# Bias products of a mixture-of-experts layer in float32r, with the steps between the expert products put in another order

## The edit

- The bias table is held as float32r in two parts, high (rows 0 to 63) and low, the remainder (rows 64 to 127). One product of 128x128 with 512 columns then gives the bias of all 64 slots and both column halves. Before there were two float32 products of 128x64, each of which the profile shows as two matmuls. The raw biases come with eight transfers instead of two; ScalarE makes the high part, VectorE the low part, ahead of the attention's first row maxima and exponentials.
- `pick_bias` is built with one VectorE copy instead of two.
- The gathering for the next expert comes between the gate and up products, and so does the turning of a pair's selection.
- The combining of a pair is split: token block 0 in the first expert of the next pair, block 1 in the second. For that the pair's outputs have two buffers, and the selection of a pair is made in its second expert.

```diff
+    c[:, C_PAIR:C_PAIR + 64] = row % 64 == np.arange(64)[None, :]
...
-        bias_tab = sb("bias_tab", [P, D])
+        bias_raw = sb("bias_raw", [P, 2, 512])
+        bias_tab = nc.alloc_sbuf_tensor_at("bias_tab", [P, 2, 512], F32R, offset=bias_at)
...
-        y_pair = gates[:, 1, 4:8, :].rearrange("p a t -> p (a t)")
+        y_bufs = [gates[:, 1, 4:8, :].rearrange("p a t -> p (a t)"), attn[:, D:2 * D]]
...
-            sp.dma_start(bias_tab[0:E, :], b_gate[0]).then_inc(ld_small, 16)
-            sp.dma_start(bias_tab[E:2 * E, :], b_up[0]).then_inc(ld_small, 16)
+            for part in range(2):
+                for h in range(2):
+                    at = 2 * E * part + E * h
+                    sp.dma_start(bias_raw[at:at + E, 0, :], b_gate[0][:, 512 * h:512 * h + 512]).then_inc(ld_bias, 16)
+                    sp.dma_start(bias_raw[at:at + E, 1, :], b_up[0][:, 512 * h:512 * h + 512]).then_inc(ld_bias, 16)
...
+            act.wait_ge(ld_bias, 16 * 8)
+            act.activation(bias_hi[2 * E:P], bias_raw[2 * E:P], ACT.Copy).then_inc(bias_hi_ready, 1)
+            act.activation(bias_tab[0:2 * E], bias_raw[0:2 * E], ACT.Copy).then_inc(bias_hi_ready, 1)
             act.wait_ge(cols_ready, 2)
+            act.wait_ge(bias_lo_ready, 1)
...
                 if bias:
-                    for h in range(2):
-                        pe.matmul(ps[SLOTS * h:SLOTS * h + SLOTS, bank, :], pick_bias[:, m, :],
-                                  bias_tab[:, 512 * h:512 * h + 512], start=True, stop=False, skip_group_check=True)
+                    if m == 0:
+                        pe.wait_ge(pick_ready, e + 1)
+                    pe.matmul(ps[:, bank, :], pick_bias[:], bias_tab[:, m, :], start=True, stop=False, skip_group_check=True)
+                    if m == 0:
+                        pe.wait_ge(xg_ready, e + 1)
...
-            def gate_and_up(n, again=None):
-                pe.wait_ge(xg_ready, n + 1)
-                product(0, n, G, x_g, again=again)
-                product(1, n, U, x_g, again=again)
...
-            def combine(pairs, slots):
+            def combine(pairs, slots, y_pair, bs=range(NB)):
 
                 pe.wait_ge(sel_t_ready, pairs)
-                for b in range(NB):
+                for b in bs:
...
                     n = i * 2 + side
-                    gate_and_up(n)
+                    product(0, n, G, x_g)
                     if not (last and side):
                         gather(n + 1)
+                    if side == 0 and not first:
+                        turn_selection(i, i * 4)
+                    product(1, n, U, x_g)
...
-                    elif side == 0:
-                        turn_selection(i, i * 4)
-                        combine(i, P)
                     if not (last and side):
                         turn_gathered(n + 1)
-                    else:
+                    if not first:
+                        combine(i, P, y_bufs[(i - 1) % 2], bs=(side,))
+                    if last and side:
                         turn_selection(E // 2, 2 * E, bank=X)
                     turn_activation(n)
...
+            dve.wait_ge(bias_hi_ready, 1)
+            dve.tensor_tensor(bias_tab[2 * E:P], bias_raw[2 * E:P], bias_hi[2 * E:P], ALU.subtract).then_inc(bias_lo_ready, 1)
             row_maxima(0)
...
-                for m in range(2):
-                    dve.tensor_copy(pick_bias[:, m, :], ident[:, bass.ds(e + E * m, 1)].broadcast_to([P, SLOTS]))
+                dve.tensor_copy(pick_bias[:].rearrange("p (h c) -> p h c", c=SLOTS),
+                                pairs_id[:, :, bass.ds(e, 1)].broadcast_to([P, 2, SLOTS])).then_inc(pick_ready, 1)
...
                     n = i * 2 + side
+                    if not (last and side):
+                        select(n + 1, n + 1)
                     gate_part(n)
+                    if side == 1:
+                        if not first:
+                            dve.wait_ge(sel_turned, i)
+                        select_pair(i)
                     dve.wait_ge(pieces_used, n * PIECES + 3)
                     if not (last and side):
                         pick_biases(n + 1)
-                        select(n + 1, n + 1)
-                    if side == 0 and not first:
-                        select_pair(i - 1)
-                    if last and side:
-                        dve.wait_ge(sel_turned, E // 2 - 1)
-                        select_pair(E // 2 - 1)
                     up_part(n)
```

More of the change, by code:

```diff
@@ L64 @@
 QA, KA, QB, KB = 0, 4, 8, 14
-C_ID, C_TRI, C_ONE, C_IOTA, C_EID, C_COS, C_SIN = 0, 128, 256, 384, 448, 449, 481
-N_CONST = 513
+C_ID, C_TRI, C_ONE, C_IOTA, C_EID, C_COS, C_SIN, C_PAIR = 0, 128, 256, 384, 448, 449, 481, 513
+N_CONST = 577
 MASK_A = [(0, 128), (128, 256)]
@@ L144, in layer @@
         mix_t = qk_t[:, 0:8, :]
+        gates_at = nc.sbuf_base + (-nc.sbuf_base) % 32
         gates = sb("gates", [P, 2, KT, SEQ])
         o_t = sb("o_t", [P, 6, SEQ])
+        work_at = nc.sbuf_base + (-nc.sbuf_base) % 32
         work_at = nc.sbuf_base + (-nc.sbuf_base) % 32
@@ L161, in layer @@
         cols = sb("cols", [P, 32])
-        bias_tab = sb("bias_tab", [P, D])
+        bias_at = nc.sbuf_base + (-nc.sbuf_base) % 32
+        bias_raw = sb("bias_raw", [P, 2, 512])
+        bias_tab = nc.alloc_sbuf_tensor_at("bias_tab", [P, 2, 512], F32R, offset=bias_at)
         b_dn = [v_tok[0:E, 1, 768:1280], msk[0:E, D:D + 512]]
@@ L186, in layer @@
         sel = work[:, 0:128].rearrange("p (b c) -> p b c", c=SLOTS)
-        pick_bias = work[:, 128:256].rearrange("p (m c) -> p m c", c=SLOTS)
+        pick_bias = nc.alloc_sbuf_tensor_at("pick_bias", [P, 2 * SLOTS], F32R, offset=work_at + 128 * 4)
+        bias_hi = nc.alloc_sbuf_tensor_at("bias_hi", [P, 2, 512], F32R, offset=gates_at)
         sel_p = work[:, 1536:1792].rearrange("p (b c) -> p b c", c=2 * SLOTS)
@@ L213, in layer @@
         iota = cst[:, C_IOTA:C_IOTA + 64]
+        pairs_id = cst[:, C_PAIR:C_PAIR + 64].rearrange("p (h e) -> p h e", e=E)
         ld_x = [sem(f"ld_x{b}") for b in range(NB)]
@@ L240, in layer @@
         res_ready = sem("res_ready")
-        bias_zero = sem("bias_zero")
+        ld_bias, bias_hi_ready, bias_lo_ready = sem("ld_bias"), sem("bias_hi_ready"), sem("bias_lo_ready")
         logit_done, rt_step = sem("logit_done"), sem("rt_step")
@@ L248, in layer @@
         pieces_used = sem("pieces_used")
+        pick_ready = sem("pick_ready")
         sel_ready, gathered, x_rows_ready = sem("sel_ready"), sem("gathered"), sem("x_rows_ready")
@@ L388, in _ @@
         def _(pool):
-            pool.memset(bias_tab[2 * E:P, :], 0.0).then_inc(bias_zero, 1)
-            pool.wait_ge(bias_zero, 1)
             pool.memset(stat[:, 60:62], -0.5).then_inc(neg_half, 1)
@@ L514, in turned_activation, with item_out @@
                    .then_inc(a_t_ready, 1)
-            def item_out(n, side):
+            def item_out(n, side, y_pair):
                 act.wait_ge(pieces_used, n * PIECES + 6)
@@ L532, in pair @@
                     turned_activation(n)
-                    item_out(n, side)
+                    item_out(n, side, y_bufs[i % 2])
             gathered_out(0)
@@ L549, in _ @@
                     turned_activation(n)
-                    item_out(n, 0)
+                    item_out(n, 0, y_bufs[0])
                     turned_selection(k + (E // 2 + 1))
@@ L776, in _ @@
             out_product(1, 0)
-            pe.wait_ge(ld_small, 16 * 4)
-            pe.wait_ge(bias_zero, 1)
+            pe.wait_ge(ld_small, 16 * 2)
+            pe.wait_ge(bias_hi_ready, 2)
+            pe.wait_ge(bias_lo_ready, 1)
             turn_residual(0, 0)
@@ L912, in _ @@
             pe.wait_ge(y_ready, 2 * E)
-            combine(E // 2, P)
+            combine(E // 2, P, y_bufs[(E // 2 - 1) % 2])
             count = pe.value_load(over_i[0:1, 16:17], min_val=0, max_val=MAX_OVER)
@@ L920, in _ @@
                     turn_gathered(n)
-                    gate_and_up(n, again=k)
+                    product(0, n, G, x_g, again=k)
+                    product(1, n, U, x_g, again=k)
                     turn_activation(n)
@@ L925, in _ @@
                     turn_selection(k + (E // 2 + 1), n * 2 + 2)
-                    combine(k + (E // 2 + 1), SLOTS)
+                    combine(k + (E // 2 + 1), SLOTS, y_bufs[0])
         @block.vector
```

## The program it belongs to

```python
def moe_ffn(h, w_router, b_router, w_gate, b_gate, w_up, b_up, w_down, b_down):
    logits = (xt @ w_router) + b_router
    top_val, top_idx = lax.top_k(logits, TOP_K)          # TOP_K = 4 of N_EXPERTS = 32
    probs = jax.nn.softmax(top_val, axis=-1)
    ...
    def expert_block(args):
        xb, e = args
        g = xb @ w_gate[e] + b_gate[e]
        u = xb @ w_up[e] + b_up[e]
        g = jnp.minimum(g, 7.0)
        u = jnp.clip(u, -7.0, 7.0)
        a = g * jax.nn.sigmoid(1.702 * g) * (u + 1.0)
        return a @ w_down[e] + b_down[e]
    ...
    y = jax.ops.segment_sum(y_rows * row_p[:, None], row_tok, num_segments=T)
```

## The kernel as it stood

| what | value |
|---|---|
| time, median of 3 runs | 1176.71 us (1176.54 to 1179.47) |
| the profiled execution's own time | 1178.41 us |
| its span in the profile | 1176.5 us |
| TensorE busy, matmuls | 1111.0 us, 94% |
| VectorE busy | 304.5 us, 26% |
| ScalarE busy | 199.2 us, 17% |
| read from HBM | 437.29 MB |
| granted TensorE clock, mean | 0.994 of full speed |

### Profiler output for the unedited kernel

The page is one execution under the profiler, slowest core; times in us unless marked ns, Lnnn a source line. Parts: engine busy times, 40 slices in busy tenths (PEclk is TensorE's granted clock), DMA queues, the critical chain, the costliest instruction groups (busy, mean ns, idle before and its releaser), DMA issues.

```text
span 1176.5 us, 12337 instructions
## 1 busy us (share of the span) xinstructions
PE 1111.0 (94%) x5370; PEld 525.3 (45%) x5370; DVE 304.5 (26%) x719; ACT 199.2 (17%) x339; POOL 5.5 (0%) x12
## 2 busy tenths in 40 slices
PE   7999999989999999999999999999999999999996
PEld 5888888533434333333333333333333333333332
DVE  7566666331111111111111111111111111111112
ACT  5345453011011111111111011111111111011111
POOL 1000000000000000000000000000000000000000
PEclk9999999999999999999999999999999999999998
DMA  9644216889999999999999999999999999999992
GB/s 355 231 166 156 106 75 268 343 347 408 427 411 429 429 427 427 427 427 428 427 427 427 428 428 428 427 428 428 428 427 428 427 427 428 427 427 428 428 428 90
DMA packets 44043, 439.16 MB, mean 373 GB/s; under 512 B 3770, under 2 KB 5074, under 8 KB 19412
## 3 DMA queue, kind: packets, MB, share of 16 engines
q1 hardware_dynamic: 43972, 438.35, 89.3%
q10 hardware_dynamic: 16, 0.00, 0.0%
HBM read 437.29 MB, written 1.05 MB: 373 GB/s over the span
## 4 chain that ended last, share of the span: by engine, by line
PE 93%; ACT 3%; issue 2%; DVE 1%; DMA 1%; SPq 0%; POOL 0%; DVEq 0%; POOLq 0%; ACTq 0%
PE ps L835 57%; PE ps L862 5%; PE ps L803 5%; PE ps L827 5%; PE ps L564 4%; PE ps L750 2%; PE ps L602 2%; PE ps L627 2%; PE ps L594 2%; ACT gates L507 2%; PE ps L674 1%; PE ps L675 1%; PE ps L676 1%; PE ps L659 1%; ACT o_t L512 1%
## 5 line engine op out<-in xcount | busy, mean ns | idle before, releaser
L1225 DVE TENSOR_SCALAR gates<-ps 128x512 f32<-128x512 f32 x32 | 22.1, 692 | 485.3 <-PE ps L835 485.3
L835 PE MATMUL ps<-wd,gates 128*64 128x512 f32 x512 | 113.7, 592 | 0.0
L835 PE MATMUL ps<-wg,gates 128*64 128x512 f32 x512 | 113.7, 592 | 0.0
L835 PE MATMUL ps<-wu,o_t 128*64 128x512 f32 x352 | 78.0, 595 | 7.8 <-issue 4.4
L835 PE MATMUL ps<-attn,gates 128*64 128x512 f32 x352 | 79.5, 592 | 0.0
L519 ACT ACTIVATE gates<-ps 64x512 f32<-64x512 f32 x64 | 37.8, 591 | 233.1 <-PE ps L835 232.3
L835 PE MATMUL ps<-wu,gates 128*64 128x512 f32 x320 | 72.3, 592 | 0.0
L835 PEld LDWEIGHTS ps<-wd,gates 128*64 128x64 f32 x512 | 40.1, 137 | 69.8 <-issue 69.8
L835 PEld LDWEIGHTS ps<-wg,gates 128*64 128x64 f32 x512 | 40.1, 137 | 69.8 <-issue 69.8
L862 PE MATMUL ps<-gates,o_t 128*128 128x512 f32 x128 | 59.2, 605 | 10.2 <-ACT o_t L503 8.9
L827 PE MATMUL ps<-bias_tab,work 128*64 128x512 f32 x256 | 66.7, 593 | 0.7 <-DVE gates L1219 0.7
(11 more groups left out here) (169 smaller groups left out, 1276.8 us busy)
## 6 DMA issues: line engine op xcount, KB each, us to landing
wg<-in_w_up_dram SPq DMA_DIRECT2D x22, 2048.0 KB, 22.6
wu<-in_w_down_dram SPq DMA_DIRECT2D x22, 2048.0 KB, 24.7
wd<-in_w_gate_dram SPq DMA_DIRECT2D x22, 2048.0 KB, 22.7
attn<-in_w_gate_dram SPq DMA_DIRECT2D x11, 2048.0 KB, 24.1
slot_wv<-in_w_gate_dram SPq DMA_DIRECT2D x11, 2048.0 KB, 21.0
slot_xh<-in_w_up_dram SPq DMA_DIRECT2D x11, 2048.0 KB, 21.2
attn<-in_w_up_dram SPq DMA_DIRECT2D x11, 2048.0 KB, 21.8
slot_wv<-in_w_down_dram SPq DMA_DIRECT2D x11, 2048.0 KB, 23.3
```

The costliest lines, as they stand in the source:

```text
L835: mm = pe.matmul(ps[SLOTS * h:SLOTS * h + SLOTS, bank, :], lhs[:, k, :], ring[n % RING][:, r, 512 * h:512 * h + 512], start=(k == 0 and no ...
```

## Measured

Change in run time: -0.2%.

| | before | after |
|---|---|---|
| time, median of 10 runs each | 1176.92 us (1176.54 to 1179.47) | 1174.67 us (1173.92 to 1177.43) |
| ratio, 95% interval | | 0.998 (0.9971 to 0.9989) |
| the profiled execution's own time, span | 1178.41, 1176.5 us | 1173.92, 1172.1 us |
| TensorE busy | 1111.0 us | 1095.9 us |
| read from HBM | 437.29 MB | 437.58 MB |

The account below looks back on a forecast made before the run. Transfers, 29.4 us an expert, were taken to bound the kernel once the stock of landed pieces is used up. Against 1176.7 us, 4 plus 3 less 1.5 gave 5.5 us less; it predicted 1171.0 us, range 1166 to 1177.

Parts of the forecast that it names:

- Transfers would bind: Expert stage: six pieces need 29.4 us of transfer per expert, so nearly all time saved on TensorE becomes waiting for weights.
- The slack of the last piece, 4 us: End of the experts: the last piece landed 4.0 us before TensorE used it; those 4 us would be gained.
- A denser stream and an earlier first use, 3 us: First experts: transfers denser than 409 GB/s against 427, first piece used 0.6 us earlier; together 3 us gained, an estimate.
- The start, 1.5 us: Before the attention's first exponentials: two ScalarE copies and one VectorE subtraction cost about 1.5 us, an estimate.
- TensorE's saving, 56 us: Expert stage: bias products at about a quarter of 0.86 us save 41 us; hidden waits add perhaps 15 us.
- The clock, named as the way to a slower end: Final products and tail: idle TensorE gets half clock more often; 1181 us with the start's delay at 4 us; slower: chance 0.08.

## Afterwards

### Why the prediction was right in direction and wrong in size

The forecast was 1171.0 us, 5.7 us faster than before; measured were 1174.67 us, 2.25 us faster (2.57 on a second chip). The time lies in the stated range of 1166 to 1177, the gain is less than half of the forecast. (The forecast's terms, 4 + 3 - 1.5 = 5.5 us, give 1171.2 us; it said 1171.0.)

**The main cause.** The change takes 41 us from TensorE, but the last piece of the expert weights landed only 3.7 us before TensorE came to use it. Once these 3.7 us are used up the transfers set the time, and the rest of the 41 us became waiting for weights. Both halves are measured. With a quarter of the expert bytes left out, the kernel before took 1176.61 us, within 0.4 us of the 1176.99 us of its second profile with all bytes, and the changed one 1135.39 us: 41.2 us is what the change is worth where transfers do not bind. With all bytes, the last piece landed at 1155.0 us in a second profile of the kernel before and at 1154.9 us after the change. TensorE began it at 1158.68 and at 1155.58 us. From there to the end of the execution every profile has 18.3 to 18.4 us (1176.99 - 1158.68, 1173.92 - 1155.58). So between these two executions the gain is 3.1 us: 3.0 us of it is slack, 0.1 a shorter stream.

**Transfers would bind: right.** The forecast's central step was that TensorE's work can shrink, but not the 29.4 us that an expert's six pieces take to transfer, so that nearly all of the saving becomes waiting. The chain of waits after the change is 32% DMA, in a middle of unchanged 427 to 428 GB/s. The Trainium skill, "DMA: Bandwidth & Descriptors", section "Where 436 GB/s comes from", puts the ceiling of the 16 ports at 435 GB/s; the trace's 427 to 428 lies just under it. The same section says that for transfers between HBM and SBUF the HBM side, about 358 GB/s for a core, binds; with one core running, the trace has more than that, and the measurement decides.

**The slack of the last piece, 4 us: right in size, but not all of it to be had.** The forecast counted the whole time for which the last piece lay ready. It was 3.7 to 4.0 us, of which 3.0 to 3.3 were taken. What is left is 0.7 us, because the last wait on the chain is not for the last down piece but for the last up piece (until 1145.07 us); 1.91 us of combining, put there by the new order, the turning, and a down product of 7.10 us come behind it.

**A denser stream and an earlier first use, 3 us: wrong, the term that failed.** The forecast let the stream of transfers grow denser in the first experts, where it moved 409 instead of 427 GB/s, and start earlier. But the last piece landed only 0.1 us earlier than in the second profile of before. TensorE's first gate product, then SyncE's issues of the first and the third reused buffer, first in that second profile of before, then in the profile after:

```profile
244.62 3.60 PE L835 MATMUL ps<-attn,gates 128*64 128x512 f32 x16
...
248.26 0.33 SPq L324 DMA_DIRECT2D attn<-in_w_up_dram  x1
255.99 0.33 SPq L324 DMA_DIRECT2D wg<-in_w_down_dram  x1
```
```profile
244.02 5.06 PE L851 MATMUL ps<-attn,gates 128*64 128x512 f32 x16
...
249.12 0.33 SPq L332 DMA_DIRECT2D attn<-in_w_up_dram  x1
258.28 0.33 SPq L332 DMA_DIRECT2D wg<-in_w_down_dram  x1
```

From the first reissue of a buffer to the last landing passed 906.7 us before (248.26 to 1155.0) and 905.7 after (249.12 to 1154.9): 1.0 us shorter, but it started 0.9 us later. The first profile of before has 908.0 us (247.96 to 1156.0) for the same way, so 1.0 us is less than two executions of one kernel differ by. Two things stood against the term. The first piece was used 0.6 us earlier than in that profile of before, as forecast (0.3 us earlier than in the first), but part of its product ran at half clock, and it took 5.06 us instead of 3.60. In another execution of the changed kernel it took 3.65 us and the first reissue came at 247.96 us, so the change does not bring this delay every time; the profile of the other order alone has it too, with the first reissue at 249.70 us. And the gathering, moved ahead of the up product, lets the up pieces be released later: from the first reissue to the third passed 9.2 us in both profiles of the changed kernel and 9.4 with the other order alone, but 7.7 in both profiles of before and 7.45 with the float32r bias alone in the old order. The stretch from 280 to 300 us stayed at 409 GB/s after the change; with the bias alone it was 421, the last piece landed at 1153.0 us, and the best run took 1172.33 us, against 1173.47 us for the best of twenty runs of the whole change. This fits an order that gives back, at the start of the stream, some of what the shorter bias product brings; how much of the difference comes from there was not isolated. The medians (1177.14 us for the bias alone) do not show it: with the bias alone the six runs over 1176 us have mean clocks of 0.989 to 0.994, the four others 0.993 to 0.996.

**The start, 1.5 us: oversized.** The forecast took off 1.5 us for the splitting of the bias table ahead of the attention. It costs two ScalarE copies of 1.05 and 1.06 us and a VectorE subtraction of 1.22 us, but at the output projection's end the issues were only 0.5 us behind (226.40 against 225.93 us).

**TensorE's saving, 56 us: oversized, without effect.** The forecast had 41 us for the biases and 15 us for waits that the other order hides. A float32r product of 128x128 with 512 columns takes 0.43 us here, not a quarter of 0.86. So the biases give 28 us (64 times 0.43), which leaves some 13 of the measured 41 for the order. It changes nothing at the end as long as transfers bind.

**The clock, named as the way to a slower end: it acts, elsewhere.** The forecast put the danger into the final products: TensorE, idle in every expert, would be granted half the clock more often. What the profiles show is half clock in the first experts, where the transfers wait for buffers to be released. In one execution of the changed kernel the clock was granted at 0.83 from 260 to 280 us and at 0.93 from 280 to 300. The gate product of the second expert took 9.26 us instead of 7.0, though TensorE had not been idle for more than 0.8 us at a time in the first expert, ahead of it. The transfers fell to 362 GB/s, the last up piece landed 3.72 us later than in the other profile, and the execution took 3.71 us longer. Three of the first ten runs took over 1176 us, and the median lies 0.75 us above the profiled execution; that is, by inference from this one profile, most of the rest between 3.1 and 2.25 us. Added up: 3.0 us of slack instead of 4, 0.1 us instead of 1.5 from the stream and the start together, and 0.75 us lost to the slower executions give 2.3 us. In that slow execution of the changed kernel the clock fell once more between 850 and 950 us (a mean of 0.98), in the middle of waits for transfers, and the rate there stayed at 428 GB/s. The Trainium skill, "TensorE: Matmul & The Clock Gate", section "HAM oscillation — how this bites in real kernels", has a kernel whose waits for DMA bring the clock down; here 35 idle times of TensorE ended by a weight transfer, of up to 1.8 us, left it at 1.00 from 650 to 1145 us in the first profile after. Why the changed kernel, and each half of it, falls to a mean clock of 0.989 to 0.993 in many runs where the kernel before has 0.994 or 0.995 in nearly all, stays open.

### What to carry to other kernels

Where an engine and a stream of transfers are within 2% of each other (28.8 us of work and 29.4 us of transfers an expert here), work out when the last bytes land before counting what a change saves: that distance, not the saved work, bounds the gain (3.7 us here, of 41 us saved). Once the stream binds, look at what starts it and keeps it full in its first rounds, that is at when each buffer is released: here other work ahead of a product that releases one spread the first three reissues from 7.7 to 9.2 us.

### What the runs showed of the hardware that was not expected

- A float32r matmul with 128x128 weights and 512 columns occupied TensorE for 0.42 to 0.43 us at full clock, half of the 0.86 us of two float32 products of 128x64 with 512 columns each.
- The variants that wait for transfers spread more from run to run than the kernel before beside them: 1172.3 to 1178.4 us for the float32r bias alone (before 1176.8 to 1180.1), 1173.3 to 1179.6 for the order alone and 1173.5 to 1177.9 for the whole change (before 1176.3 to 1178.5). In the first measurement of the whole change the difference was small, 3.5 us against 2.9. The transfer rate was 427 to 428 GB/s in the middle of every profile with all bytes; what differed in the two profiles after was the clock that TensorE was granted in the first two experts.
